# Expert gates of half a token tile by indirect transfers instead of one-hot products, and key selection on VectorE from 80 candidate sums

### What does this kernel compute?

```python
def block(xi):                                   # PEER_HEADS 8, PEER_NKEYS 128, PEER_TOPK 16
    n = xi.shape[0]
    q = (xi @ w_q).reshape(n, PEER_HEADS, 2, PEER_KEY_DIM)
    s = jnp.einsum('nhpc,hpkc->nhpk', q, sub_keys).astype(jnp.float32)
    ts, ti = lax.top_k(s, PEER_TOPK)
    cand_s = (ts[:, :, 0, :, None] + ts[:, :, 1, None, :]).reshape(n, PEER_HEADS, PEER_TOPK * PEER_TOPK)
    cand_i = (ti[:, :, 0, :, None] * PEER_NKEYS + ti[:, :, 1, None, :]).reshape(n, PEER_HEADS, PEER_TOPK * PEER_TOPK)
    best_s, best_p = lax.top_k(cand_s, PEER_TOPK)
    idx = jnp.take_along_axis(cand_i, best_p, axis=-1)
    gate = jax.nn.softmax(best_s, axis=-1)
    act = jax.nn.gelu(jnp.einsum('nd,nhkd->nhk', xi, u[idx]).astype(jnp.float32), approximate=False)
    return jnp.einsum('nhk,nhkd->nd', (gate * act).astype(xi.dtype), v[idx])
```

### What does the change do?

The last tile's first 64 tokens get their gates by indirect transfers as well (128 more, of 64 lanes), and the other 64 by one-hot products. VectorE makes only the 80 sums whose two ranks can lie among the best 16, decodes their places, and forms the key numbers itself by a product and a reduction; GpSimd has only the transfers left. A batch has 11 weight tiles in place of 10. The zeroing of `sums` (320 tokens wide, not 256) goes with each of the first 16 items.

```diff
-SPREAD_TOKENS = P
+SPREAD_TOKENS = 64
 SCATTERED = DENSE - SPREAD_TOKENS
+LANES = (0, P, P, P - SPREAD_TOKENS)
+PER_PICK, SHIFTED_AT = 11, 8
+PAIRS_OF = ((0, 1, 16), (1, 8, 8), (8, 16, 1))
+NPAIR, LONE = 80, 9
...
-        TURN, SPREAD_FROM, PER_STEP = 54, 56, 1
+        TURN, SPREAD_FROM, PER_STEP = 53, 55, 1
...
-            cand = f.sb("cand", [P, G, K, K])
+            cand = f.sb("cand", [P, G, NPAIR])
...
-                if i % 3 < 2 and 2 * (i // 3) + i % 3 < BLANKS:
-                    k, n = 2 * (i // 3) + i % 3, PEER_KEYS // BLANKS
+                if i < BLANKS:
+                    n = PEER_KEYS // BLANKS
                     sp.wait_ge(S["blank"], 1)
...
                 for r in range(K):
-                    at = h * K + r
-                    pool.indirect_dma_start(cells, bass.IndirectOffsetOnAxis(ap=cell_u[:, t, at:at + 1], axis=0),
-                                            pick[:, t, 2, at:at + 1], None, compute_op=ALU.add)\
+                    at, lanes = h * K + r, slice(0, LANES[t])
+                    pool.indirect_dma_start(cells, bass.IndirectOffsetOnAxis(ap=cell_u[lanes, t, at:at + 1], axis=0),
+                                            pick[lanes, t, 2, at:at + 1], None, compute_op=ALU.add)\
                         .then_inc(added[t - 1], 16)
 
-            groups = iter([(h, t) for h in range(HP // 2) for t in range(1, NT - 1)])
             pool.memset(zeros[:, :], 0.0).then_inc(S["blank"], 1)
-            for b in range(B):
-                pool.wait_ge(S["hot_done"], b + 1)
-                for j in range(2):
-                    last = pool.tensor_tensor(hot[:, j, :, :, :], hot[:, j, :, :, :],
-                                              key_of(b, j).unsqueeze(2).to_broadcast([P, G, K, K]), ALU.mult)
-                chain(last)
-                for w in (8, 4, 2):
-                    chain(pool.tensor_tensor(hot[:, :, :, :, 0:w], hot[:, :, :, :, 0:w], hot[:, :, :, :, w:2 * w],
-                                             ALU.add))
...
-            for h, t in groups:
-                add_gates(h, t)
-            for t in range(1, NT - 1):
+            pool.wait_ge(S["zeroed"], 16 * BLANKS)
+            for h in range(HP // 2):
+                for t in range(1, NT):
+                    add_gates(h, t)
+            for t in range(1, NT):
                 pool.wait_ge(added[t - 1], 16 * K * (HP // 2))
             pool.sem_inc(S["scattered"], 1)
...
-                chain(dve.tensor_tensor(cand[:, :, :, :], pair[:, :, 0, :].unsqueeze(3).to_broadcast([P, G, K, K]),
-                                        pair[:, :, 1, :].unsqueeze(2).to_broadcast([P, G, K, K]), ALU.add))
+                at = 0
+                for a, end, width in PAIRS_OF:
+                    shape, n = [P, G, end - a, width], (end - a) * width
+                    last = dve.tensor_tensor(cand[:, :, at:at + n].rearrange("p g (a b) -> p g a b", b=width),
+                                             pair[:, :, 0, a:end].unsqueeze(3).to_broadcast(shape),
+                                             pair[:, :, 1, 0:width].unsqueeze(2).to_broadcast(shape), ALU.add)
+                    at += n
+                chain(last)
                 split_lo()
...
-                if b:
-                    finish(b - 1)
-                    find_cells(b - 1)
...
-                dve.tensor_single_scalar(spot[:, 0, :, :], bp[:, :, :], 4, ALU.logical_shift_right)
-                chain(dve.tensor_single_scalar(spot[:, 1, :, :], bp[:, :, :], K - 1, ALU.bitwise_and))
+                dve.tensor_single_scalar(spot[:, 0, :, :], bp[:, :, :], 3, ALU.logical_shift_right)
+                chain(dve.tensor_single_scalar(spot[:, 1, :, :], bp[:, :, :], 7, ALU.bitwise_and))
                 chain(dve.tensor_copy(placef[:, :, :, :], spot[:, :, :, :]))
-                if b:
-                    dve.wait_ge(S["hot_used"], b)
+                eight, low = placef[:, 0, :, :], placef[:, 1, :, :]
+                dve.tensor_scalar(extra[:, 1, :, :], eight, 1.0, 8.0, ALU.is_equal, ALU.mult)
+                chain(dve.scalar_tensor_tensor(extra[:, 0, :, :], eight, float(LONE), low, ALU.is_ge, ALU.mult))
+                chain(dve.tensor_tensor(low, low, extra[:, 0, :, :], ALU.subtract))
+                dve.scalar_tensor_tensor(eight, eight, 1.0, extra[:, 0, :, :], ALU.max, ALU.add)
+                chain(dve.tensor_tensor(low, low, extra[:, 1, :, :], ALU.add))
...
-                last.then_inc(S["hot_done"], 1)
+                chain(last)
+                for j in range(2):
+                    last = dve.tensor_tensor(hot[:, j, :, :, :], hot[:, j, :, :, :],
+                                             key_of(b, j).unsqueeze(2).to_broadcast([P, G, K, K]), ALU.mult)
                 split_lo()
+                chain(last)
+                for j in range(2):
+                    last = dve.tensor_reduce(picks(b, j).rearrange("p t (h r) -> p t h r", h=2),
+                                             hot[:, j, :, :, :].rearrange("p (t h) r k -> p t h r k", h=2),
+                                             AX.X, ALU.add)
+                split_lo()
+                chain(last)
+                finish(b)
+                find_cells(b)
```

More of the change, by code:

```diff
@@ L1569, in phase_peer @@
         a_out = s.sb("a_out", [P, 4, T])
-        keyT, gateT = s.sb("keyT", [P, 2, P]), s.sb("gateT", [P, P])
+        keyT, gateT = s.sb("keyT", [P, 2, SPREAD_TOKENS]), s.sb("gateT", [P, SPREAD_TOKENS])
         pick = s.sb("pick", [P, NT, 3, P])
-        lane, column = s.sb("lane", [P, 1]), s.sb("column", [P, NT - 2])
-        expert, cell_f = s.sb("expert", [P, NT - 1, P]), s.sb("cell_f", [P, NT - 1, P])
-        row_u, cell_u = s.sb("row_u", [P, P], U32), s.sb("cell_u", [P, NT - 1, P], U32)
+        lane, column = s.sb("lane", [P, 1]), s.sb("column", [P, NT - 1])
+        row_u, cell_u = s.sb("row_u", [P, P], U32), s.sb("cell_u", [P, NT, P], U32)
         a_own, h_own = s.sb("a_own", [P, PICKS]), s.sb("h_own", [P, PICKS])
@@ L1578, in phase_peer @@
             gain = f.sb("gain", [P, KD])
+            expert, cell_f = f.sb("expert", [P, NT, P]), f.sb("cell_f", [P, NT, P])
             keys = f.sb("keys", [P, HP, PEER_KEYS])
@@ L1583, in phase_peer @@
             tif = f.sb("tif", [P, 2, NT * 4, K])
-            cand = f.sb("cand", [P, G, K, K])
+            cand = f.sb("cand", [P, G, NPAIR])
             bs, bp = f.sb("bs", [P, 2, G, K]), f.sb("bp", [P, G, K], U32)
             spot = f.sb("place", [P, 2, G, K], U32)
-            placef = f.sb("placef", [P, 2, G, K])
+            placef, extra = f.sb("placef", [P, 2, G, K]), f.sb("extra", [P, 2, G, K])
             hot = f.sb("hot", [P, 2, G, K, K])
@@ L1595, in phase_peer @@
             f = Scope(nc, second, "pg")
-            slices = f.sb("slices", [P, 2, PEER_KEYS, SLICE_TOKENS])
+            slices = f.sb("slices", [P, PEER_KEYS, SLICE_TOKENS])
             hot1, hot2 = f.sb("hot1", [P, 4, SPREAD, 3, P], BF16), f.sb("hot2", [P, 4, SPREAD, P], BF16)
-            gates, gate_16 = f.sb("gates", [P, 3, P]), f.sb("gate_16", [P, P], BF16)
+            gates, gate_16 = f.sb("gates", [P, 3, SPREAD_TOKENS]), f.sb("gate_16", [P, SPREAD_TOKENS], BF16)
         a_in, gate = s.sb("a_in", [P, 4, DENSE]), s.sb("gate", [P, 2, SLICES, QUAD, SLICE_TOKENS])
@@ L1603, in phase_peer @@
         names = ("keys_landed", "w_hi", "w_lo", "item_done", "taken", "scored", "score_taken", "vector_steps",
-                 "sc_used", "shifted", "exped", "hot_done", "hot_used", "picked", "turned", "gpsimd_steps",
+                 "sc_used", "shifted", "exped", "picked", "turned",
                  "hot_ready", "spread", "spread_taken", "gated", "h_hi", "h_lo", "rows_done",
-                 "rows_added", "keys_ready", "blank", "zeroed", "scattered", "places_ready", "h_own_ready", "macs")
+                 "rows_added", "keys_ready", "blank", "slice_stored", "zeroed", "scattered", "places_ready", "h_own_ready", "macs")
         S = {n: s.sem(n) for n in names}
         a_fetched = [s.sem(f"a_fetched{k}") for k in range(2)]
-        added = [s.sem(f"added{t}") for t in range(1, NT - 1)]
+        added = [s.sem(f"added{t}") for t in range(1, NT)]
         row_landed = [s.sem(f"row_landed{k}") for k in range(ROW_SLOTS)]
@@ L1613, in phase_peer @@
         a_stored, a_landed = ([s.sem(f"{n}{k}") for k in range(4)] for n in ("a_stored", "a_landed"))
-        slice_stored = [s.sem(f"slice_stored{k}") for k in range(2)]
         def spreads_after(i):
@@ L1624, in wait_slices @@
         def wait_slices(engine):
-            for k in range(2):
-                engine.wait_ge(slice_stored[k], 16 * len(range(k, SLICES, 2)))
+            engine.wait_ge(S["slice_stored"], 16)
         def picks(b, j):
@@ L1652, in store_hidden, with store_slice @@
                     sp.dma_start(hidden[n, :, :], a_out[:, n % 4, :]).then_inc(a_stored[n % 4], 16)
-            def store_slice(g):
-                sp.wait_ge(S["spread_taken"], (g + 1) * SLICE_TOKENS // SPREAD)
```

(61 more changed lines are left out.)

### What did one profiled run look like?

How to read it: one execution, slowest core, us unless ns; L and a number is a source line. 1 busy time by engine, 2 the same in 40 slices (tenths; PEclk the granted TensorE clock), 3 DMA queues, 4 the chain that set the end, 5 groups by cost and what they waited for, 6 DMA issues and landing times.

```text
span 2588.5 us, 33928 instructions
## 1 busy us (share of the span) xinstructions
PE 2552.3 (99%) x12655; PEld 2113.8 (82%) x12655; DVE 1525.7 (59%) x3280; ACT 933.0 (36%) x1522; POOL 1025.2 (40%) x683
## 2 busy tenths in 40 slices
PE   9999999999999999999999999999999999999998
PEld 7887788888888888888888888877977788788887
DVE  4236549997788322226888888843974445433323
ACT  4225533333344322223333333443334442422222
POOL 4321103488888888406777777110360000000000
PEclk9998999999999999999999999999999999999999
DMA  4210357555666766559999999833332134233322
GB/s 156 77 33 33 99 187 231 176 123 147 135 167 155 200 145 143 147 182 322 371 370 371 365 371 371 297 101 82 85 90 63 42 90 137 84 97 98 98 98 74
DMA packets 330947, 427.89 MB, mean 165 GB/s; under 512 B 58720, under 2 KB 246912, under 8 KB 330272
## 3 DMA queue, kind: packets, MB, share of 16 engines
q1 hardware_dynamic: 271392, 358.39, 42.7%
q0 software_dynamic: 59392, 67.34, 10.6%
HBM read 362.59 MB, written 63.05 MB: 164 GB/s over the span
## 4 chain that ended last, share of the span: by engine, by line
PE 84%; ACT 1%; DVE 1%; issue 1%; DMA 0%; ACTq 0%; SPq 0%; DVEq 0%
PE bank L209 27%; PE bank L213 27%; PE bank L212 26%; PE bank L1876 1%; PE bank L2710 1%; PE bank L2685 1%; PE bank L1859 1%; PE bank L2668 0%; PE bank L2708 0%; PE bank L2698 0%; PE bank L563 0%; ACT s_wh L2417 0%; PE bank L2720 0%; ACT s_junk L2500 0%; PE bank L2696 0%
## 5 line engine op out<-in xcount | busy, mean ns | idle before, releaser
L1918 DVE TENSOR_TENSOR pe_wl<-pe_raw,pe_wh 128x1024 fp32r<-128x1024 f32 x270 | 351.5, 1303 | 368.1 <-ACT pe_wh L1774 367.8
L1704 POOL DMA_INDIRECT scratch_sums<-pe_pick,pe_cell_u x256 | 430.4, 1681 | 77.7 <-issue 77.3
L209 PE MATMUL bank<-pe_xh,pe_wh 128*128 128x512 f32 x1152 | 452.9, 393 | 1.1 <-DVE pe_xl L540 1.0
L213 PE MATMUL bank<-pe_xh,pe_wl 128*128 128x512 f32 x1152 | 448.6, 389 | 0.0
L212 PE MATMUL bank<-pe_xl,pe_wh 128*128 128x512 f32 x1152 | 448.5, 389 | 0.0
L1774 ACT ACTIVATE pe_wh<-pe_raw 128x1024 fp32r<-128x1024 f32 x270 | 285.8, 1058 | 304.3 <-PE bank L213 304.3
L2772 DVE TENSOR_TENSOR s_wl<-s_raw,s_wh 128x1024 fp32r<-128x1024 f32 x143 | 179.5, 1257 | 269.1 <-ACT s_wh L2417 267.6
L213 PE MATMUL bank<-pe_wh,pe_hl 128*128 128x512 f32 x768 | 298.8, 389 | 0.0
L209 PE MATMUL bank<-pe_wh,pe_hh 128*128 128x512 f32 x768 | 298.8, 389 | 0.0
L212 PE MATMUL bank<-pe_wl,pe_hh 128*128 128x512 f32 x768 | 298.8, 389 | 0.0
L213 PEld LDWEIGHTS bank<-pe_xh,pe_wl 128*128 128x128 f32 x1152 | 216.2, 188 | 45.7
(11 more groups left out here) (470 smaller groups left out, 4631.2 us busy)
## 6 DMA issues: line engine op xcount, KB each, us to landing
pe_raw<-in_peer_u SPq DMA_DIRECT2D x128, 512.0 KB, 4.1
pe_raw<-in_peer_v SPq DMA_DIRECT2D x128, 512.0 KB, 6.3
scratch_hidden<-pe_a_out SPq DMA_DIRECT2D x128, 256.0 KB, 2.2
pe_a_in<-scratch_hidden SPq DMA_DIRECT2D x128, 192.0 KB, 5.8
s_raw<-in_w_in SPq DMA_DIRECT2D x48, 512.0 KB, 3.8
s_raw<-in_w_gate_up SPq DMA_DIRECT2D x44, 512.0 KB, 3.9
scratch_sums<-pp_zeros SPq DMA_DIRECT2D x16, 1024.0 KB, 6.2
pe_added_gate<-scratch_sums SPq DMA_DIRECT2D x32, 512.0 KB, 8.7
```

The lines of the kernel that those rows point to most:

```text
L209: first = pe.matmul(out, lhs[0], rhs[0], start=start, stop=False, skip_group_check=skip)
L213: return pe.matmul(out, lhs[1], rhs[0], start=False, stop=stop, skip_group_check=skip)
L1704: pool.indirect_dma_start(cells, bass.IndirectOffsetOnAxis(ap=cell_u[:, t, at:at + 1], axis=0), pick[:, t, 2, at:at + 1], None, compute_op ...
L1918: dve.tensor_tensor(wl[:, i % RING, :], raw[:, i % RAW, :], wh[:, i % RING, :].bitcast(F32), ALU.subtract).then_inc(S["w_lo"], 1)
```

### How long did it take before?

| | value |
|---|---|
| time, median of 3 | 2585.82 us |
| span of the profiled execution | 2588.5 us |
| TensorE busy | 2552.3 us, 99% |
| VectorE busy | 1525.7 us, 59% |
| ScalarE busy | 933.0 us, 36% |
| GpSimd busy | 1025.2 us, 40% |
| DMA mean | 165 GB/s |

### What was predicted before the run?

TensorE was taken to bound the kernel where the change acts. From 2585.8 us, 13.5 us of one-hot products came off and 0.7 us was added, giving 2573 us, range 2569 to 2604.

### Faster or slower?

New time over old: 1.0105, so slower.

The changed kernel takes 2613.39 us, the median of 3 runs (2611.49 to 2614.50), against 2585.82 before: ratio 1.0105, 95% interval 1.0087 to 1.0123, or 27.6 us slower.

The account below looks back on a forecast made before the run.

Parts of the forecast that it names:

- The step that failed: GpSimd's queue: 128 new transfers have 190 to 200 us, 1.5 us each; at 64 lanes they fit, held likelier.
- the other side: GpSimd's transfers: cost doesn't fall with lanes, 384 end at 1180, TensorE waits some 42 us, 2614 us; slower: 0.26.
- a good quarter of the chance: Whole kernel: chance of 0.26 given to slower; faster by over 0.2% had 0.62, within 0.2% 0.12.
- the gain on TensorE: One-hot products on TensorE: 192 of 384 fewer, at 70 ns each, give 13.5 us.
- the room: GpSimd's queue before the sums' first read, 13 us earlier, perhaps 15 us slack: 190 to 200 us for new transfers.
- a draw: VectorE's key selection: searches save some 8 us a batch; product and reduction add 9 us, decoding 1.5 us.

### Why was the prediction wrong?

**The main cause.** An indirect transfer that adds costs GpSimd nearly the same whether it carries 16 lanes or 128: as a rule 1.54 us for 128, 1.42 for 64, 1.30 for 16, and 0.30 between two of them. So the 128 new ones lengthened its queue by 227 us, and only some 196 of them were free: without the new ones the other 256 end at 943 us, and the sums that the transfers make had to be ready near 1139 us for the first products with `v`. They were ready 37 us too late, and TensorE, which sets the time of the whole stage, stood still for 37.4 us. With those 128 transfers left out and all else kept, the kernel took 2574.3 us, 39 less than the 2613.4 of the change and 11.3 less than before. With 16 of them left out, it took 2583.7, and the wait fell from 37.4 to 9.8 us.

**The step that failed.** The forecast was 2573 us. It held that the 128 new transfers, at 64 lanes, would need no more than 1.5 us each, because a good part of the 1.54 us would go by lanes. No row showed a transfer with fewer lanes; that was a guess, and on it hung whether the kernel would become faster or slower. With the 0.30 us between two, 1.5 us each would have needed a transfer of 1.20 us. It took 1.42 as a rule, and with the longer ones and the gaps the 128 cost 1.78 us each. 128 x 0.28 are 36 us, the size of the wait. Cutting the lanes to 16 brought a transfer only to 1.30 us; a wait of 26.4 us was left, and the kernel took 2601.3 us. The Trainium skill, DMA: Bandwidth & Descriptors, section "Anatomy of one DMA — SWDGE (gpsimd) path", calls descriptor generation small and says that many descriptors can be emitted before their cost shows. On the slope the trace agrees, by 1.30 against 1.54 us for 16 and 128 lanes; that 1.30 us are left at 16 lanes is more than that suggests, and the measurement decides.

**Right: the other side, as it was named.** It was said that at a cost that doesn't fall with lanes, 384 transfers at 1.9 us end at 1180, TensorE waits 42 us, and the time is 2614. They went at 1.90 us each, ended at 1173, the wait was 37.4, and the time was 2613.4. The range ended at 2604 and left this case out, though a slower kernel had been given a good quarter of the chance.

**Right: the gain on TensorE.** 192 one-hot products fewer at 70 ns were put at 13.5 us, and the busy time of these products fell from 27.0 to 13.5 us. TensorE's stretch up to the first product with `v` became 12.3 us shorter without its wait, and with the new transfers left out the kernel was 11.3 us faster than before. No run says where the last microsecond or two went; equal runs of one kernel differ by more (2585.54 to 2588.89 us before).

**Right: the room.** SyncE was to ask for the sums 13 us earlier than before, near 1123 us, with about 15 us of slack behind that. It asked at 1120.4 us, and by the run with 16 transfers fewer a first read near 1138.6 would have cost nothing: 18 us. With the new transfers left out the other 256 ended at 943 us (forecast 936), so the room for the new ones was some 196 us, inside the 190 to 200 of the forecast. Only the time of a transfer was wrong.

**Right: selection on VectorE is not a loss.** It was put as a draw for VectorE with at most a microsecond of stall for TensorE; there was no stall, and VectorE's share fell from 97% to 89% in the stretch from 450 to 550 us. The groups of the kernel after from 350 to 700 us:

```profile
L1899 DVE TENSOR_TENSOR pe_wl<-pe_raw,pe_wh 128x1024 fp32r<-128x1024 f32 x60 | 73.0, 1219 | 51.2 <-ACT pe_wh L1757 51.1
...
L1995 DVE TENSOR_TENSOR pp_hot<-pp_hot,pp_tif 128x2048 f32<-128x2048 f32 x8 | 18.0, 2289 | 0.1
...
L2000 DVE TENSOR_REDUCE pe_pick<-pp_hot 128x128 f32<-128x2048 f32 x8 | 17.9, 2278 | 0.0
...
L1910 DVE FIND_INDEX8 pp_bp<-pp_bs,pp_cand 128x8 uint32<-128x80 f32 x64 | 13.7, 234 | 0.0
```

The product and the reduction added 35.9 us over four batches, 9 a batch as forecast. An index search fell from 420 to 234 ns; with the maxima and replacements the searches became 29.4 us shorter, 7.4 a batch where 8 were forecast. A further gain was in no sum: in the same stretch a weight split fell from 1566 to 1219 ns on average, and 60 of them make 21 us.

**The order on SyncE is a side matter.** TensorE's wait names a weight split, because SyncE stood in front of the last up tile's load while it waited for the transfers. With SyncE's next weight loads issued ahead of that wait and nothing left out the kernel took 2607.2 us, 6 less: TensorE did the last item with `u` and then waited 31.6 us for the first gated values.

### What carries over to other kernels?

When work goes over to an engine that is off the critical path, add up its queue to the end and set it against the moment when the result is first needed; its busy share (40% here) says nothing. For indirect transfers like these that sum goes by their number and hardly by their lanes: halving the lanes of one saved 8%. Bytes did not show either: in the kernel after, gathers of 128 rows of 4 KB (0.94 to 1.99 us) held GpSimd no longer than gathers of 128 single numbers (0.94 to 1.91 us). Where a wait ends on a load or a split, look at what the queue that issued the load was doing before: here the named releaser was the split of a weight tile, and the cause was a load held back for 54 us in SyncE's queue, behind its wait for the transfers.

### What was not expected of the hardware?

- The 1.30 us that a transfer of only 16 lanes still takes on GpSimd, and the 2 to 2.5 ns for each further lane (1.42 less 1.30 us over 48, 1.54 less 1.42 over 64).
- How much VectorE's splits had suffered beside GpSimd's element-wise passes. Before, they took 1226 ns as a rule and up to 5645; from 350 to 700 us they averaged 1566. With those passes gone they averaged 1219 there and never took more than 1296, though the indirect transfers went on from 443 us. VectorE's maxima over 128 scores took 275 ns in both kernels. The Trainium skill, SBUF — State Buffer, section "Who interferes with whom", says that a VectorE instruction with two inputs in SBUF contends with a GpSimd instruction that reads SBUF, and that its second input comes through a shared interface. The traces fit it (a split has two such inputs, a maximum one), but no run here isolated it.
- The wait has a tail. The clock granted to TensorE was 0.55 while it stood still, 0.80 over the next 8 us and 1.00 after that, and the first item cost 1.7 us more.
